# The z-gate and grouped RMSNorm of one head group moved into the chunk scan of the next group, in an 8-core hybrid SSD and attention layer

### What does this kernel compute?

```python
D_MODEL = 2048; SEQ = 8192; SSM_GROUPS = 4; SSM_CHUNK = 128; SSM_STATE = 128
a_in = _rmsnorm(h, attn_norm_g[i])
proj = a_in @ w_in[i]
z, xbc, dt_raw, q, k, v = jnp.split(proj, [o1, o2, o3, o4, o5], axis=-1)
xbc = jax.nn.silu(_causal_dwconv(xbc, conv_w[i], conv_b[i]))
xs, bm, cm = jnp.split(xbc, [SSM_INNER, SSM_INNER + SSM_GROUPS * SSM_STATE], axis=-1)
dt = jax.nn.softplus(dt_raw + dt_bias[i])
y = _ssd(xs_h, dt, a_neg, bm, cm)                      # chunked scan, 4 groups of 8 heads
y = y + d_skip[i][:, None] * xs_h
y = y.reshape(b, s, SSM_INNER) * jax.nn.silu(z)        # the z-gate
y_ssm = _rmsnorm(y.reshape(b, s, SSM_GROUPS, SSM_INNER // SSM_GROUPS),
                 ssm_norm_g[i].reshape(SSM_GROUPS, SSM_INNER // SSM_GROUPS))   # grouped RMSNorm
...
h = h + jnp.concatenate([y_ssm, y_att], axis=-1) @ w_out[i]
```

### Which lines change?

The z stage is cut into `zgate_group(g)`, one group's 4 blocks and their norm. During the scan loop of group g (1 to 3) the recorded stream of `zgate_group(g - 1)` is emitted in 9 pieces, one behind each `chunkB`; `zgate_group(3)` follows the last group by itself. The barrier between scan and z stage is gone. In the z-gate each weight slab is now loaded right in front of its own matmuls in program order, not one slab ahead. The sums of squares are no longer accumulated in three PSUM banks over 4 blocks: each tile's matmul starts afresh in one of two banks and DVE adds it to `gacc` in SBUF; Ln and Exp then run on 1152 columns at once. To free room, the diagonal matrices of the main pass's convolution are built again for each group in a small `dgm` (24 products of 128x128 on DVE), in place of `dg`, and the new buffers lie where `dg` was.

```diff
+        dgm, o_ = ar.alloc_at("dgm", [128, 24, 128], BF16, DG_OFF)
...
+        gacc, o_ = ar.alloc_at("gacc", [128, 1152], F32, o_)
...
-        def conv_main(cblk, src_pre, dstT, dst_ap):
+        def conv_main(cblk, li, src_pre, dstT, dst_ap):
...
-                    mm(pcv[:, 0:384], dg[:, cblk * 4 + k, :], src_pre[:, tt * 384 + k:tt * 384 + k + 384], k == 0, k == 3,
-                       [dg, src_pre], [pcv])
+                    mm(pcv[:, 0:384], dgm[:, li * 4 + k, :], src_pre[:, tt * 384 + k:tt * 384 + k + 384], k == 0, k == 3,
+                       [dgm, src_pre], [pcv])
...
+        def zgate_group(g):
+            glag = []
+
+            def gn_step(tt_, qq_, first):
+                pq = ps_sq[zc[0] % 2]
+                cols_ = slice(tt_ * 384, (tt_ + 1) * 384)
+                mm(pq[:, 0:384], ones[:, :], qq_[:, :], True, True, [ones, qq_], [pq])
+                if first:
+                    CP(dve, gacc[:, cols_], pq[:, 0:384], [pq], [gacc])
+                else:
+                    TTo(dve, gacc[:, cols_], gacc[:, cols_], pq[:, 0:384], ALU.add, [gacc, pq], [gacc])
+
+            for sl in range(2):
+                cur = wload(w_in_z(2 * g + sl))
+                for bb in range(2):
+                    blk = 4 * g + 2 * sl + bb
+                    for tt in range(3):
+                        c0 = 128 + tt * 384
+                        cols = slice(tt * 384, (tt + 1) * 384)
+                        pj = ps_pj[pcnt[0] % 2]
+                        pcnt[0] += 1
+                        for k in range(16):
+                            mm(pj[:, 0:384], cur[:, k, bb * 128:(bb + 1) * 128], xg10[:, k, c0:c0 + 384], k == 0, k == 15,
+                               [cur, xg10], [pj])
...
+                        TTo(dve, z_[:, :], pj[:, 0:384], rstd10[:, c0:c0 + 384], ALU.mult, [pj, rstd10], [z_])
+                        A(s_[:, :], z_[:, :], AF.Silu, [z_], [s_])
+                        TTo(dve, ycs[:, blk, cols], ycs[:, blk, cols], s_[:, :], ALU.mult, [ycs, s_], [ycs])
+                        A(q_[:, :], ycs[:, blk, cols], AF.Square, [ycs], [q_])
+                        glag.append((tt, q_, blk % 4 == 0))
+                        if len(glag) > 1:
+                            gn_step(*glag.pop(0))
+            while glag:
+                gn_step(*glag.pop(0))
+            A(gacc[:, :], gacc[:, :], AF.Ln, [gacc], [gacc], scale=1.0 / 512, bias=EPS)
+            A(gacc[:, :], gacc[:, :], AF.Exp, [gacc], [gacc], scale=-0.5)
+            for b4 in range(4):
+                bk = g * 4 + b4
+                STT(ycs[:, bk, :], ycs[:, bk, :], vec[:, V_GSSM + bk:V_GSSM + bk + 1], gacc[:, :], ALU.mult, ALU.mult,
+                    [ycs, vec, gacc], [ycs])
...
+            for li, (_s, _w, cblk_, _d, _a) in enumerate(jobs):
+                for k in range(4):
+                    TS(dve, dgm[:, li * 4 + k, :], ident[:, :], cw[:, cblk_, k:k + 1], ALU.mult, [ident, cw], [dgm])
...
+            zp = []
+            if g >= 1 and stage not in ("ssd", "ssd_g0"):
+                kb.record()
+                zgate_group(g - 1)
+                zp = kb.stop()
+            zper = (len(zp) + 8) // 9
             chunkA(0)
             for c in range(9):
                 if c + 1 < 9:
                     chunkA(c + 1)
                 chunkB(c)
+                zp = kb.replay(zp, zper)
+            zp = kb.replay(zp)
...
+        zgate_group(3)
...
         kb.barrier()
         ar.top = MB_TOP
...
-        nxt = wload(w_in_z(0))
-        for sl in range(8):
-            cur = nxt
-            if sl < 7:
-                nxt = wload(w_in_z(sl + 1))
-            for bb in range(2):
...
```

More of the change, by code:

```diff
@@ L595, in _main_pass @@
         ar.top = MB2_TOP
+        dgm, o_ = ar.alloc_at("dgm", [128, 24, 128], BF16, DG_OFF)
+        zt = []
+        szb = []
+        gsq = []
+        for i_ in range(2):
+            t_, o_ = ar.alloc_at(f"zt{i_}", [128, 384], F32, o_)
+            zt.append(t_)
+            t_, o_ = ar.alloc_at(f"szb{i_}", [128, 384], F32, o_)
+            szb.append(t_)
+            t_, o_ = ar.alloc_at(f"gsq{i_}", [128, 384], BF16, o_)
+            gsq.append(t_)
+        gacc, o_ = ar.alloc_at("gacc", [128, 1152], F32, o_)
+        assert o_ <= DG_OFF + 24576, o_
         wsl = [ar.alloc(f"wsl{i}", [128, 16, 256], BF16) for i in range(3)]
@@ L660, in conv_main @@
                 for k in range(4):
-                    mm(pcv[:, 0:384], dg[:, cblk * 4 + k, :], src_pre[:, tt * 384 + k:tt * 384 + k + 384], k == 0, k == 3,
-                       [dg, src_pre], [pcv])
+                    mm(pcv[:, 0:384], dgm[:, li * 4 + k, :], src_pre[:, tt * 384 + k:tt * 384 + k + 384], k == 0, k == 3,
+                       [dgm, src_pre], [pcv])
                 A(dst_ap(tt), pcv[:, 0:384], AF.Silu, [pcv, vec], [dstT], bias=cbv(cblk))
+        ps_sq = []
+        for t_ in (ps_cv, ps_trb):
+            v_ = T(psum[:, (2 if t_ is ps_cv else 3) * 512:(3 if t_ is ps_cv else 4) * 512], "ps_sq")
+            v_.b = t_.b
+            ps_sq.append(v_)
@@ new lines, in _main_pass @@
+        zc = [0]
+        w_in_z = lambda j_: w_in[:, :, O_Z + j_ * 256:O_Z + (j_ + 1) * 256]
+        def zgate_group(g):
[20 more added lines that the diff above has]
+                               [cur, xg10], [pj])
+                        z_ = zt[zc[0] % 2]
+                        s_ = szb[zc[0] % 2]
+                        q_ = gsq[zc[0] % 2]
+                        zc[0] += 1
+                        TTo(dve, z_[:, :], pj[:, 0:384], rstd10[:, c0:c0 + 384], ALU.mult, [pj, rstd10], [z_])
[13 more added lines that the diff above has]
+                    [ycs, vec, gacc], [ycs])
@@ L685, in _main_pass @@
                     conv_main(*prev)
-                prev = (cblk, pr, dstT, dst_ap)
+                prev = (cblk, ji, pr, dstT, dst_ap)
             conv_main(*prev)
@@ L772, in _main_pass @@
             return
+        zgate_group(3)
+        XG_OFF = ar.offs["xg10"]
+        if stage == "gate":
+            dump_bf(ycs, 16, 1152)
+            return
         kb.barrier()
         ar.top = MB_TOP
-        XG_OFF = ar.offs["xg10"]
         wsl = []
@@ L780, in _main_pass @@
             wsl.append(t_)
[L781 to L789, removed]
@@ L790, in _main_pass @@
-        glag = []
-        w_in_z = lambda j: w_in[:, :, O_Z + j * 256:O_Z + (j + 1) * 256]
-        nxt = wload(w_in_z(0))
-        for sl in range(8):
-            cur = nxt
-            if sl < 7:
-                nxt = wload(w_in_z(sl + 1))
-            for bb in range(2):
[L798 to L837, removed]
         yca = ar.alloc("yca", [128, 16, 1152], BF16)
```

### What does the profiler show before the change?

One profiled execution on the slowest core, in us unless ns is written; L12 is line 12 of the kernel. 1 busy time (PEld: TensorE's weight loads), 2 busy tenths in 40 slices (PEclk: granted clock), 3 DMA queues, 4 the chain that ended last, 5 costly groups with the idle time before them and its releaser, 6 DMA issues.

```text
span 5488.9 us, 69878 instructions; the slowest of 8 cores (5450.4 to 5488.9 us)
## 1 busy us (share of the span) xinstructions
PE 4096.3 (75%) x24073; PEld 2223.0 (40%) x24073; DVE 1933.3 (35%) x4369; ACT 1568.3 (29%) x2845; POOL 571.2 (10%) x595
## 2 busy tenths in 40 slices
PE   1999999889999456653845555556978989888878
PEld 0444444444445223321424333444645454545523
DVE  2444444444445133333343222221113233333316
ACT  1444444444432422111324434443030000000051
POOL 0000000000000021222002222221101111101000
PEclk9999999999999577765978777777989999999989
DMA  7111111111100402211321132114955555546344
GB/s 122 39 40 38 40 34 32 32 38 36 40 28 1 95 7 24 24 24 16 46 21 16 16 28 20 16 16 51 114 61 51 66 54 61 57 52 67 40 61 100
DMA packets 508010, 236.31 MB, mean 43 GB/s; under 512 B 342256, under 2 KB 473776, under 8 KB 507664
## 3 DMA queue, kind: packets, MB, share of 16 engines
q0 software_dynamic: 457456, 144.65, 25.7%
q1 hardware_dynamic: 50208, 87.19, 5.3%
HBM read 368.05 MB, written 8.39 MB: 69 GB/s over the span
## 4 chain that ended last, share of the span: by engine, by line
PE 65%; DVE 11%; DMA 8%; ACT 7%; issue 7%; DVEq 0%; POOL 0%; ACTq 0%; POOLq 0%; SPq 0%
PE psum L131 65%; DVE arena L131 11%; ACT arena L131 7%; DMA arena<-w_in 6%; DMA arena<-w_down 1%; DMA out<-arena 1%; DVEq L105 0%; ACT L131 0%; DMA arena<-w_out 0%; POOL arena L131 0%; ACTq L105 0%; DMA arena<-xT 0%; POOL arena L142 0%; DMA arena<-pos 0%; POOLq L105 0%
## 5 line engine op out<-in xcount | busy, mean ns | idle before, releaser
L131 PE MATMUL psum<-arena 128*128 128x512 bf16 (+7 forms) x24073 | 4096.3, 332 | 1386.2 <-DVE arena L131 883.1
L131 PEld LDWEIGHTS psum<-arena 128*128 128x128 bf16 (+2 forms) x24073 | 2223.0, 103 | 3259.0 <-issue 1872.4
L131 DVE TENSOR_TENSOR arena<-psum,arena 128x512 bf16<-128x512 bf16 (+12 forms) x1501 | 836.8, 558 | 2556.7 <-PE psum L131 2266.1
L131 ACT ACTIVATE arena<-arena 128x512 bf16<-128x512 f32 (+11 forms) x1390 | 729.0, 569 | 1242.1 <-DVE arena L131 1164.4
L131 ACT ACTIVATE arena<-psum,arena 128x128 f32<-128x128 f32 (+3 forms) x728 | 395.0, 547 | 1929.7 <-PE psum L131 1889.3
L131 DVE TENSOR_TENSOR arena<-arena 128x256 f32<-128x256 f32 (+8 forms) x525 | 293.0, 558 | 342.0 <-ACT arena L131 210.4
L131 ACT ACTIVATE arena<-psum 128x512 bf16<-128x512 f32 (+6 forms) x573 | 293.3, 517 | 277.3 <-PE psum L131 254.5
L131 DVE SCALAR_TENSOR_TENSOR arena<-arena,psum 128x128 f32<-128x128 f32 (+1 forms) x928 | 332.7, 359 | 92.6 <-PE psum L131 17.8
L142 POOL DMA_DIRECT2D arena<-w_in x71 | 81.9, 1156 | 2395.6 <-DVE arena L131 1750.0
L131 ACT ACT_TABLE_LOAD x154 | 197.6, 1283 | 467.2 <-PE psum L131 264.8
L131 POOL TENSOR_TENSOR arena<-arena 128x256 f32<-128x256 bf16 (+3 forms) x224 | 224.2, 1013 | 566.0 <-ACT arena L131 282.2
(11 more groups left out here) (10 smaller groups left out, 35.8 us busy)
## 6 DMA issues: line engine op xcount, KB each, us to landing
arena<-xT SPq DMA_DIRECT2D x240, 256.0 KB, 2.8
arena<-w_up POOLq DMA_DIRECT2D x88, 512.0 KB, 6.8
arena<-w_in POOLq DMA_DIRECT2D x24, 1024.0 KB, 11.1
arena<-w_down POOLq DMA_DIRECT2D x32, 704.0 KB, 8.8
arena<-w_out POOLq DMA_DIRECT2D x16, 1024.0 KB, 15.2
arena<-w_in POOLq DMA_DIRECT2D x5, 2048.0 KB, 19.0
arena<-xT SPq DMA_DIRECT2D x48, 171.0 KB, 5.4
arena<-w_in POOLq DMA_DIRECT2D x32, 256.0 KB, 5.0
```

Source lines behind the costliest of these rows:

```text
L131: ins = getattr(eng.h, name)(**kw)
```

### How long did it take before?

| what | value |
|---|---|
| timed runs | 5493.96 and 5749.84 us, median 5621.9 us |
| the profiled execution | 5489.99 us; span of its slowest core 5488.9 us |
| spans of the 8 cores | 5450.4 to 5488.9 us |
| busy share of the span | PE 75%, DVE 35%, ACT 29%, POOL 10% |
| chain that ended last | PE 65%, DVE 11%, DMA 8%, ACT 7%, issue 7% |
| mean granted TensorE clock | 0.870 to 0.875 of full speed |

### What was expected?

The prediction took the scan to be bound by latency and the z stage by TensorE. Chunks 190 us plus loop ends and diagonals 45 us minus z stage 157 us gave 80 us over 5490 us: 5570 us, range 5490 to 5650 us.

### Did it help?

The kernel now needs 1.1% more time.

The change makes the kernel about 1.1% slower: the ratio to the kernel before is 1.0109, 95% interval 1.0083 to 1.0134, about 60 us. The median of all its executions is 5556.88 us against 5516.26 us before; both medians hold executions in which cores of a die ran at a lower granted clock, the ratio leaves them out. The profiled execution took 5547.2 us (span of its slowest core 5546.2 us, core 3; before 5488.9 us, also core 3).

The account below looks back on a forecast made before the run.

Parts of the forecast that it names:

- Which resource bounds the scan: In the scan: bound by latency, a chunk lasting 9.50 us, TensorE busy 3.0 to 3.3 us of 10, granted clock 0.50.
- The gap in the chunk: Between state matmul and next Exp, 3.2 us before: 23 z matmuls (3.7 to 7.4 us), a tail, two table loads; chunk 16.5 us.
- 27 chunks that grow by 7 us each, 190 us: In the three scan loops carrying z-gate pieces: each of 27 chunks lasts 7 us longer, adding about 190 us.
- The loop's end and the diagonals: 45 us: Behind and between loops: the norm's closing products, later slab loads and rebuilt diagonals add about 45 us.
- The z stage: minus 157 us: At the kernel's end: only group 3, about 50 us of the stage's 207, is left, so about 157 us go.
- The other side: In the scan loops: denser matmuls lift the clock, tails hide under the next tile's matmuls; chunk 13 us, kernel 5455 us.

### Why was the prediction right in direction and too high in size?

The main cause of the measured outcome, in one place. The z stage at the end lost 160.9 us and the groups gained 209.0 us, because the pieces of the z-gate were put on the serial chain of the scan and not beside it: over seven chunk periods of a loop TensorE's busy time grew by 38.5 us and its idle time did not shrink, it was 45.5 us before and 52.5 us after. With the z-gate emitted in one piece behind each loop, all else as in the change, the kernel took 1.0017 of the time before, not 1.0109: cutting it into nine pieces is what costs the time, 64.3 us a group in place of 49.7. And with the nine pieces kept and Silu replaced by Exp in the loops (another function, for the price alone), so that ScalarE changes no table there, it took 0.9994: the table loads alone are as large as the loss.

**Which resource bounds the scan.** The forecast said that it is bound by latency, with TensorE busy a third of the time at a granted clock of 0.50, and that idle TensorE time would not take the new work for free. This held. From a loop's first to its eighth chunk passed 65.7 us before and 112.1 us after, as the mean of three loops. About 20 of the added 46 us are the projection matmuls (a run with nothing but them in the loops took 85.5 us); 11 are the product, Silu, product and Square behind them and the sums, and 16 the table loads.

**The gap in the chunk.** The forecast read 3.2 us from the state matmul to the next Exp, and put into it a piece of 3.7 to 7.4 us and a tail on which the next chunk's VectorE and ScalarE work waits, two table loads with it. The trace has that: 6.8 us with the piece, then product, Silu, product, then a table load of 1.28 us, and Exp after 10.9 us. In the chunk read here the other load, for Silu, lay beside the piece's matmuls and not in the chain. Seven chunks held 14 table loads, two to a chunk, as forecast. A chunk was forecast at 16.5 us; it took 15.9 on average (111.2/7, in the first of the three loops).

To order the work by sets of functions is a rule of the Trainium skill, too, in "ScalarE: Activation LUTs", section Rules for kernel authors: do all functions of one set before switching to another. The trace agrees: without its 14 loads the stretch was 14.5 us shorter. The same page, section What ACT_TABLE_LOAD costs, gives 1283 ns for a load, as in this trace, and 1380 ns for a drain with it. No drain shows in this trace: the load stands 0.13 us behind the matmul that it waits for and the function that follows 0.01 us behind the load (matmul to 2203.95, load at 2204.08 for 1.28 us, Exp at 2205.37), and a load was worth 1.04 us by the run without them, where the page's two figures add up to 2.66 us; for this kernel the measured 1.04 us counts.

**The step that failed: 27 chunks that grow by 7 us each, 190 us.** The mechanism of this step was right and its size was not: it measured 156 us. A loop of nine chunks has eight intervals, and they grew by 51.1, 50.9 and 54.1 us, 156 us in all; the chunk grew by 6.5 us, not 7. So 21 us of the miss are three intervals too many and 12 us the half microsecond in each of the other 24. The ninth piece isn't a chunk's worth: it stands behind the last inter-chunk matmul, and what it costs is part of the loop's end. This term is 34 us too high, and it makes the forecast's plus 80 us out of what was about 60.

**The loop's end and the diagonals: 45 us.** It came to 53 us (209.0 - 156.1). Of these 14 are the diagonals: built once only, three groups started 14.0 us sooner. The rest, 13.1 us a group, is the tail of the last piece and the norm, whose 9.9 us (from the table load at 2304.90 to 2314.80) stand in front of the current group's back-transposed products, with TensorE idle 10.76 us. The forecast also booked the later slab loads here, and these were worth nothing: over the three loops and what lies between them TensorE waited for VectorE and ScalarE, and for no transfer.

**The z stage: minus 157 us.** It was minus 160.9. Group 3 alone took 60.2 us from its scan's back-transposed products to the end of its norm, with no wait for a first slab, which before the change took 17.5 us.

**The other side.** The forecast named a chunk of 13 us, by a higher clock and hidden tails, and 5455 us. The clock did rise, from 0.50 to 0.70, but the tails did not hide: 27 of the 46 us that seven chunks grew are the gate's work behind the matmuls and the table loads. That the side exists was shown by other placing: with four smaller pieces to a chunk, where TensorE had been idle, and with Exp in place of Silu, so no table loads, the seven chunks took 77.3 us, and the kernel 5415.99 and 5416.64 us, where the one before took 5488.13 to 5500.93 us on the same chip, 1.3 to 1.5% less. The placing alone gave a ratio of 1.0019 to the kernel before, and leaving out the loads alone 0.9994.

**The sum.** The forecast was 190 + 45 - 157, about 80 us on 5490 us, 5570 us; in the traces it was 156 + 53 - 161, with 9 us outside of the stages 57 us. The ratio of 1.0109 says 60 us. The forecast's way was slower, within 2%, and so it came out; its range of 5490 to 5650 us held the median of 5556.88 us. The forecast counted its 80 us from 5490 us, near the lower of the two times known then (5493.96 us), not from their median of 5621.9 us, below which 5570 us would read as a gain. Over 23 executions the kernel before has a median of 5516.26 us, so the lower one was the better base.

### What carries over to other kernels?

Idle time of an engine that waits in a serial chain isn't free room: as this case has it, work that is put in program order between two links is free only if it fits the gap there, with all that its results make the other engines do in order. Cut such work to the size of the gaps and put each piece into one, and count the gaps, not the idle total. Look first at what the two streams would take turns with on ScalarE: here Exp and Silu in turn cost 1 us for each change of table, as much as the entire loss, and it took both cures for the interleaving to pay. The second was a stand-in here, Exp for Silu, which changes what is computed; whether a gate written with functions of one table keeps the gain isn't shown.

### What did the runs show of the hardware that was not expected?

In these runs the granted clock doesn't follow from the busy share of TensorE alone. Over the seven chunks it was 0.73 with the table loads left out, 0.78 with the projection matmuls alone, and 0.91 with smaller pieces and no table loads, while TensorE was busy 60%, 62% and 61% of the stretch (57.8/96.7, 51.9/83.7, 47.1/77.3). Before the change it was 0.50 at 31% (20.1/65.6), after it 0.70 at 53% (58.6/111.2). These three runs differ in how the matmuls are spread over a chunk, and in how many run in a microsecond: 2.7, 2.9 and 3.5 (259/96.7, 243/83.7, 271/77.3). A matmul is also shorter at the higher clock (0.32 us from one z matmul to the next at the start of a piece, 0.16 us at its end), so a busy share is itself partly made by the clock. Which of these moves the clock, and which only follows it, isn't shown.
